# Moving the modulation half pieces between the heads of the attention

## The diff under test

Only the list that places the halves changes. Halves 0 to 3 stay behind head 0. Before, halves 4 to 21 followed one each behind heads 1 to 18, and 22 and 23 both behind head 19. Now head 1 has none, half 4 comes behind head 2, one each follows up to half 10 behind head 8, halves 11 and 12 are both behind head 9, 13 to 17 behind heads 10 to 14, 18 and 19 both behind head 15, and 20 to 23 behind heads 16 to 19. Layer 1 stops at half 15, so there head 9 has two and head 15 has none in both kernels. `slab_end` is rewritten for empty entries; the slab of halves 0 to 7 now ends at head 5 and not 4, the other ends are where they were, and with it the bias sum of that slab comes one head later.

```diff
-HALVES = [range(4)] + [range(n + 3, n + 4) for n in range(1, 19)] + [range(22, 24)]
+HALVES = [range(4), range(0)] + [range(n + 2 + (n > 9) + (n > 15), n + 3 + (n > 8) + (n > 14)) for n in range(2, 20)]
 
 
 def slab_end(s):
-    return next(n for n in range(20) if HALVES[n][-1] >= 8 * s + 7)
+    return next(n for n in range(20) if 8 * s + 7 in HALVES[n])
```

## What the kernel has to compute

```python
def ada_modulation(cond, w, b):
    m = jax.nn.silu(cond) @ w + b            # w: 1024 x 6144
    return m.reshape(cond.shape[0], 6, D_MODEL)

def diff_attention(q, k, v, lam):
    ...
        s = jnp.einsum('bqhmd,bkhmd->bhmqk', qblk, k).astype(jnp.float32) * scale
        p = jax.nn.softmax(s, axis=-1)
        pd = p[:, :, 0] - lam * p[:, :, 1]
        return jnp.einsum('bhqk,bkhe->bqhe', pd.astype(v.dtype), v)

for l in range(DEPTH):                       # 2 layers
    m = ada_modulation(c, w_ada[l], b_ada[l])
    h = modulate(x, m[:, 0], m[:, 1])
    proj = h @ w_in[l]
    ...                                      # attention, chunk MLP, HGRN2 -> mixed
    x = layer_norm(ALPHA * x + m[:, 2][:, None, :] * (mixed @ w_out[l]), ...)
    h = modulate(x, m[:, 3], m[:, 4])
    y = moe_ffn(h, ...)
    x = layer_norm(ALPHA * x + m[:, 5][:, None, :] * y, ...)
```

## The kernel as it stood

| | us |
|---|---|
| median of 3 runs | 2056.37 (2056.07 to 2057.25) |
| the profiled execution, its own time | 2056.94 |
| its span in the profile | 2055.1 |
| TensorE busy | 1849.7 (90%) |
| VectorE busy | 748.4 (36%) |
| ScalarE busy | 382.0 (19%) |
| GpSimd busy | 304.4 (15%) |

### Its profile

The page is one execution under the profiler, slowest core; times in us unless marked ns, Lnnn a source line. Parts: engine busy times, 40 slices in busy tenths (PEclk is TensorE's granted clock), DMA queues, the critical chain, the costliest instruction groups (busy, mean ns, idle before and its releaser), DMA issues. The chain is left out here.

```text
span 2055.1 us, 20873 instructions
## 1 busy us (share of the span) xinstructions
PE 1849.7 (90%) x7648; PEld 944.2 (46%) x7648; DVE 748.4 (36%) x1159; ACT 382.0 (19%) x710; POOL 304.4 (15%) x368
## 2 busy tenths in 40 slices
PE   3999999788979999999899999997798899999994
PEld 1464555455454443444345545464554443433441
DVE  0036567365462111111150575746746411111104
ACT  1323122143010000000141422223410000000003
POOL 0001266000000000000130223640000000000004
PEclk9999999899979999999999999998999899999997
DMA  9421111655019797799603012126120696797944
GB/s 365 157 99 42 39 51 47 237 207 191 33 52 355 269 351 277 296 361 390 230 21 120 21 47 85 47 100 255 42 92 31 227 385 232 279 386 269 397 156 164
DMA packets 142087, 380.45 MB, mean 185 GB/s; under 512 B 9732, under 2 KB 15876, under 8 KB 135332
## 3 DMA queue, kind: packets, MB, share of 16 engines
q1 hardware_dynamic: 111840, 292.31, 37.9%
q10 hardware_dynamic: 21108, 55.36, 7.6%
q0 software_dynamic: 9040, 31.46, 4.2%
HBM read 343.65 MB, written 35.45 MB: 184 GB/s over the span
## 5 line engine op out<-in xcount | busy, mean ns | idle before, releaser
L876 PE MATMUL psum<-sb_arena 128*128 128x512 f32 (+1 forms) x1248 | 495.8, 597 | 10.5 <-DMA sb_arena<-w_up 9.1
L591 PE MATMUL psum<-sb_wA,sb_arena 128*128 128x512 f32 x800 | 363.6, 602 | 0.0
L876 PEld LDWEIGHTS psum<-sb_arena 128*128 128x128 f32 (+1 forms) x1248 | 193.2, 172 | 270.7 <-issue 258.8
L876 PE MATMUL psum<-sb_wA,sb_arena 128*128 128x512 f32 (+1 forms) x672 | 268.4, 595 | 7.2 <-DMA sb_wA<-w_up 4.6
L591 PEld LDWEIGHTS psum<-sb_wA,sb_arena 128*128 128x128 f32 x800 | 146.8, 191 | 162.9 <-issue 156.8
L1371 DVE TENSOR_TENSOR sb_arena<-sb_arena 128x320 f32<-128x320 f32 (+8 forms) x252 | 170.7, 719 | 13.4 <-POOL sb_arena L1295 3.8
L1891 DVE COPY sb_arena<-psum 128x1024 f32<-128x1024 f32 x32 | 39.2, 1225 | 337.1 <-PE psum L864 337.1
L876 PEld LDWEIGHTS psum<-sb_wA,sb_arena 128*128 128x128 f32 (+1 forms) x672 | 99.6, 165 | 111.5 <-issue 103.4
L1537 DVE COPY_PREDICATED sb_arena<-sb_masks,psum 128x640 f32<-128x640 uint8 x128 | 112.4, 878 | 89.9 <-PE psum L664 70.6
L582 PE MATMUL psum<-sb_arena,sb_wA 128*128 128x128 f32 (+1 forms) x512 | 140.4, 435 | 0.0
L832 PE MATMUL psum<-sb_wA,sb_arena 128*128 128x512 f32 x320 | 139.3, 593 | 0.0
(11 more groups left out here) (197 smaller groups left out, 1744.0 us busy)
## 6 DMA issues: line engine op xcount, KB each, us to landing
sb_arena<-w_gate SPq DMA_DIRECT2D x22, 2048.0 KB, 18.5
sb_arena<-w_down SPq DMA_DIRECT2D x22, 2048.0 KB, 16.0
sb_wA<-w_up SPq DMA_DIRECT2D x16, 2048.0 KB, 20.7
sb_arena<-w_up SPq DMA_DIRECT2D x16, 2048.0 KB, 17.4
sb_wA<-w_ada SPq DMA_DIRECT2D x13, 2048.0 KB, 7.6
sb_wA<-w_in SPq DMA_DIRECT2D x12, 2048.0 KB, 9.7
sb_arena<-w_ada SPq DMA_DIRECT2D x11, 2048.0 KB, 8.0
sb_wA<-w_gate SPq DMA_DIRECT2D x10, 2048.0 KB, 18.7
```

Of the source, the lines that this page charges most:

```text
L591: mm = pe.matmul(unit_bank(n), hT[:, k, t * P:(t + 1) * P], w[:, k, :], start=k == 0, stop=k == KD - 1)
L876: mm = pe.matmul(out[r, :], act_T[:, k, r], w[:, k, cs], start=k == 0, stop=k == kn - 1)
```

## Measured

The edit hardly moved the run time (-0.37%).

| | before, us | changed, us |
|---|---|---|
| median of 12 runs each | 2056.81 | 2051.81 (2043.42 to 2055.64) |
| changed / before, 95% interval | | 0.9963 (0.9948 to 0.9977) |
| the profiled execution, its own time | 2056.94 | 2052.78 |
| its span | 2055.1 | 2051.0 |
| attention of layer 0, first scores to first product of the output projection | 114.89 | 111.35 |

The change makes the kernel faster by 0.37%, about 7.6 us by the ratio (0.0037 x 2056.8) and 5.0 us by the medians. The 12 executions of the kernel before spread from 2052.93 to 2066.66 us.

The account below looks back on a forecast made before the run. TensorE waits for the third w_ada piece after head 1; from head 4 the VectorE and ScalarE loop sets the pace. 8.2 - 1.8 + 0.8 = 7.2 us gained, so 2049.2 us, range 2045.5 to 2053.0.

Parts of the forecast that it names:

- The main step: Attention, both layers: head 2's transposes go ahead of the third w_ada piece's wait, head 4 moves about 4.1 us; gain 8.2 us.
- the smaller terms: Attention: 1.8 us given back by second halves at heads 9 and 15, about 0.8 us returned behind head 19 of layer 0.
- the doubled heads: Second halves at heads 9 and 15 of layer 0 and head 9 of layer 1 cost 0.6 us each, 1.8 in all.
- the clock: TensorE at 1.2 GHz for about six further heads, over 1 us each: gain gone, 2057 us; slower by over 0.2%: 0.03.
- the long wait of 1.90 us: TensorE's wait in attention; the second halves at heads 9 and 15 were said to lie just behind it, not ahead.
- The end of layer 0: Behind head 19 of layer 0 one half goes instead of two, which returns about 0.8 us.
- What comes behind attention: All that follows attention starts from its end, so the shift should reach the kernel's end: 7.2 us.

## Afterwards

### Why the prediction was right

"Head n" is step n of the 20 steps of attention, and a "half" is half of a 2 MB piece of w_ada, four matrix products. The prediction forecast a gain of 7.2 us (2049.2 us, within 2045.5 to 2053.0) and the kernel took 2051.81 us, 5.0 us less by the medians and 7.6 by the ratio of 0.9963 (0.9948 to 0.9977). The main step held. Of the smaller terms the doubled heads cost 0.3 us more than forecast, and the clock, which the sum had left out, cancelled in this pair of traces by luck. The 12 executions of the changed kernel spread over 12 us, so the closeness of 7.2 to 7.6 says little by itself; what supports the account are the steps in the traces.

**The main cause: the empty head 1.** It takes two of TensorE's late half pieces ahead of the first long scores down to one, and with that 4.30 and 3.79 us off the start of head 4. The third piece of w_ada, requested once the first is used up, lands 10.9 us later (393.46 to 404.34) and that does not change. Before, its first half stood in TensorE's order ahead of head 2, which needed nothing of it. The prediction said that head 2 would go into the wait and that head 4, the first with 640 keys whose scores VectorE and ScalarE then work on for long, would come one step earlier, by 4.1 us in each layer. Measured from the first scores, its transposes moved from 29.43 to 25.13 us in layer 0 and from 26.54 to 22.75 in layer 1: 4.30 and 3.79 us. (In layer 1 the full clock had come back sooner in the kernel before: the scores of head 4 took 2.09 us there and 2.51 in layer 0.) In every trace with head 1 empty and head 2 not they stood between 25.1 and 25.5 us and between 22.4 and 22.8. With half 4 put back behind head 1, heads 9 and 15 doubled and no half behind head 19, the wait was 6.26 us again, head 4 stood at 28.41 and 26.96 us, and the time equalled that of before (0.9999). So without the empty head the start of head 4 itself varies by 1.0 us in layer 0, and the step, by this second reference, is about 3 us in layer 0 and 4.4 in layer 1. With head 2 emptied as well head 4 gained another 5.45 and 2.70 us, and the time fell to 0.9936 (0.9913 to 0.9958).

**It is order and not only the wait.** With heads 1 and 2 empty, layer 1 gained 2.70 us where only 0.76 us of waiting was left. What counts is how many half pieces stand ahead of the first scores with 640 keys. From head 4 on the loop over VectorE and ScalarE sets the pace of 4.57 us a head, and TensorE has time over for one half.

**The price of a doubled head was right at the full clock, too low where the clock fell.** The prediction had 0.6 us for each of three doubled heads, 1.8 in all, and took heads 9 and 15 both to lie just behind the long wait of 1.90 us. Only head 9 does; ahead of head 15 of layer 0 TensorE waited 0.55 us. Measured at the full clock: 0.48 us at head 15, 0.71 at head 9 (5.05 and then 4.80 us against 4.57 twice). In layer 0 of the changed kernel head 9 ran at the lower level, and it and the next head took 6.64 + 4.81 us, 2.3 more than two ordinary heads; 1.44 of these are the level itself and 0.87 the second half. The second halves together took 0.87 + 0.48 + 0.71 = 2.06 us for the 1.8. Doubled at head 8, ahead of the 1.9 us for which TensorE waits on VectorE, the second half cost nothing: 6.16 us with one half and with two.

**The end of layer 0** gave 0.87 us with one half in place of two behind head 19, where 0.8 was forecast.

**The clock was left out of the sum.** It named six further heads at the lower level (1.2 of 2.4 GHz) as the strongest way to the other side. That did not come, but single heads did, and the net was nothing: five of the heads from head 5 on ran at the lower level in either trace. In layer 1 head 5 ran at the lower level and it and head 6 took 5.78 + 4.81 us against 4.70 + 4.58 before: 1.31 us given back. Head 9 of layer 0 met it too (1.44 us). In the trace of before the level had sat at head 13 of layer 0 and head 9 of layer 1, and these did not meet it now: 1.29 and 1.42 us back. That these cancelled is luck, as the same instructions met it at other heads in a second execution.

| us | layer 0 | layer 1 |
|---|---|---|
| head 4 earlier | +4.30 | +3.79 |
| head 5 at the lower level | 0 (both kernels) | -1.31 |
| head 7 (behind a short wait at head 6 for the sum of the first slab, 0.46 us) | -0.14 | -0.15 |
| head 9, doubled; lower level in layer 0 after, in layer 1 before | -2.31 | +0.71 |
| heads 13 and 14, lower level before only | +1.29 | |
| head 15, doubled | -0.47 | |
| behind head 19 | +0.87 | |
| sum | +3.54 | +3.04 |
| measured | +3.54 | +3.05 |

**What comes behind attention** started earlier by what attention gave, as forecast; in the one pair of traces 2.5 us of it were lost again in the last 558 us, 1.8 of them among the experts (364.8 and then 366.6 us). With heads 1 and 2 empty, and with the doubled heads at 8 and 16, that stage took 364.4 us, and with half 4 put back behind head 1 it took 367.7; it goes with its granted clock (1.00 in the short ones, 0.99 in the long ones) and not with the change.

**What the clock has to do with the small differences.** With head 1 empty and no doubled head the steps promise the same gain as the change, yet the time went down by 0.14% and 0.21% in two series, and that of the changed kernel by 0.37% and 0.28%. The intervals overlap, and the mean granted clock of each execution accounts for a difference of this size. In the series that had both kernels on one chip, a run with a mean clock lower by 0.001 was longer by some 1.8 us; the means were 0.9636 for the changed kernel, 0.9624 for the one with no doubled head and 0.9629 for the kernel before. At an equal clock (an estimate, from one straight line through these 47 runs) the kernel with no doubled head is 5.2 us faster than before and the changed one 4.1, each to about 1 us. So no gain of the doubled heads at 9 and 15 is left to explain. In the other series the same working gives 3.8 us for head 1 empty alone, 0.6 for the doubled heads alone, 6.7 with them at 8 and 16, where they were free, and 10.1 for heads 1 and 2 empty.

**What stays open.** With head 1 empty alone, which puts 0.9 us more behind head 19 of layer 0, the steps give 8.1 - 0.9 = 7.2 us, and the estimates at an equal clock 3.8 and 5.2: some 2 to 3 us of the steps do not show in the time, and nothing here says where they go. The clocks of the kernel before are not on record for the series of the 7.6 us, so the share of the clock in it cannot be told. For head 5 the traces suggest that the place of the halves matters to the clock (9 of 10 stages at the lower level with head 1 empty, 1 of 4 with its half put back); for the whole program it is not shown, as runs of one kernel differ in mean clock by up to 0.007.

### What to carry to other kernels

An engine that works in order pays for a late transfer at the first place where its code asks for it: look at what stands behind that instruction and does not need it, and put it ahead, above all the work that feeds the longest chain of the other engines. Filler work is free exactly ahead of a wait that stays longer than the filler; behind the wait the same filler costs its excess. And where single executions differ by 0.3%, measure a step of 4 us in the trace from a fixed point of the same stage and set the granted clocks of the runs beside their times, before a difference of 0.1% is given a cause.

### What the runs showed of the hardware

- TensorE's granted clock made the same instruction stream in layer 0 take 108.85 us in one execution and 113.47 us in another (mean granted clock 0.94 and 0.89). The same 2.15 us wait stood ahead of head 5 in both; in one the half piece behind it took 1.06 us, in the other 1.94. The Trainium skill, page "TensorE: Matmul & The Clock Gate", section "Part 1: The HAM clock gate (the "warmup" mystery)", says that the slow level is the default, that activity releases it, and that at its start the same kernel meets a different number of slow matmuls from run to run. These two traces agree as far as the number goes, and show it in the middle of a kernel, at heads 5, 9 and 17.
- One head with a half at the lower level costs 1.44 us, although VectorE and ScalarE set the pace at the full clock: at half the speed TensorE becomes the longest (5.77 us for a head and 4.81 for the next, against 4.57 each). A head without a half, which leaves TensorE more time over, cost 0.56 us: head 17 of layer 1 took 5.13 us at the lower level and 4.56 in a second execution of the changed kernel at the full one.
- Head 5 met the lower level in 9 of 10 attention stages with head 1 empty and head 2 not, and in 1 of 4 stages with half 4 behind head 1. In the other three of these four the low stretch lay one head earlier, at the half and the scores in the step of head 4, and cost 0.13 us at most. No run tells why it lies earlier there; at head 5 it takes back 1.3 us in layer 1.
